# Experts' output products of a round packed into five passes over TensorE's column groups, two of them right behind the third part

**Profile.** How to read it: one execution, slowest core, us unless ns; L and a number is a source line. 1 busy time by engine, 2 the same in 40 slices (tenths; PEclk the granted TensorE clock), 3 DMA queues, 4 the chain that set the end, 5 groups by cost and what they waited for, 6 DMA issues and landing times.

```text
span 2313.6 us, 32308 instructions
## 1 busy us (share of the span) xinstructions
PE 2231.5 (96%) x13715; PEld 1461.1 (63%) x13715; DVE 666.5 (29%) x1414; ACT 332.8 (14%) x863; POOL 10.2 (0%) x36
## 2 busy tenths in 40 slices
PE   6999999999899999999999999999999999899999
PEld 5666777776666654555445455456577766667776
DVE  5762133353300011001101111235322136842222
ACT  3211000312100000000000000112211131431111
POOL 1000000000000000000000000000000000000000
PEclk8999999999899999999999999999999999799999
DMA  9744577510899979998999899922233445013430
GB/s 404 318 190 179 191 300 313 213 55 1 338 425 398 375 284 424 422 425 352 422 425 425 352 423 423 397 109 109 82 133 140 163 164 196 24 53 139 161 139 18
DMA packets 55698, 584.44 MB, mean 253 GB/s; under 512 B 6288, under 2 KB 6800, under 8 KB 8720
## 3 DMA queue, kind: packets, MB, share of 16 engines
q1 hardware_dynamic: 54576, 579.53, 61.8%
q10 hardware_dynamic: 992, 3.02, 0.4%
HBM read 581.47 MB, written 1.05 MB: 252 GB/s over the span
## 4 chain that ended last, share of the span: by engine, by line
PE 91%; DVE 6%; ACT 2%; issue 1%; DMA 1%; DVEq 0%; SPq 0%; ACTq 0%
PE bank L945 20%; PE bank L1135 16%; PE bank L959 9%; PE bank L1154 7%; PE bank L742 6%; PE bank L768 6%; PE bank L910 5%; PE bank L1071 4%; PE bank L1165 3%; PE bank L1082 2%; PE bank L1098 2%; PE bank L1115 1%; PE bank L1189 1%; PE bank L1060 1%; PE bank L1145 1%
## 5 line engine op out<-in xcount | busy, mean ns | idle before, releaser
L945 PE MATMUL bank<-h_t,ring 128*128 128x256 f32 x2112 | 466.1, 379 | 0.0
L945 PEld LDWEIGHTS bank<-h_t,ring 128*128 128x128 f32 x2112 | 401.1, 190 | 80.0 <-issue 28.7
L1135 PE MATMUL bank<-ring,scr 128*32 128x256 f32 (+1 forms) x3696 | 342.8, 380 | 0.0
L1135 PEld LDWEIGHTS bank<-ring,scr 128*32 128x32 f32 (+1 forms) x3696 | 198.6, 121 | 128.7 <-issue 36.2
L959 PE MATMUL bank<-ring,proj 128*128 128x512 f32 x528 | 239.2, 596 | 0.2
L1918 DVE SCALAR_TENSOR_TENSOR proj<-bank,cols,proj 128x254 f32<-128x254 f32 (+1 forms) x176 | 76.7, 477 | 344.7 <-ACT proj L2797 339.6
L959 PEld LDWEIGHTS bank<-ring,proj 128*128 128x128 f32 x528 | 100.7, 191 | 101.3 <-issue 96.3
L2058 DVE TENSOR_TENSOR scr<-scr,bank 128x128 f32<-128x128 f32 x105 | 30.2, 287 | 427.8 <-ACT scr L2832 427.8
L742 PE MATMUL bank<-ring,h_t 128*128 128x384 f32 (+1 forms) x448 | 139.3, 472 | 0.2 <-DVE scr L2219 0.2
L768 PE MATMUL bank<-h_t,ring 128*128 128x256 f32 x576 | 129.1, 385 | 3.0 <-DVE proj L1757 3.0
L1154 PE MATMUL bank<-ring,proj 128*96 128x512 f32 x268 | 126.1, 601 | 0.0
(11 more groups left out here) (481 smaller groups left out, 2041.4 us busy)
## 6 DMA issues: line engine op xcount, KB each, us to landing
ring<-in_stream SPq DMA_DIRECT2D x316, 1536.0 KB, 9.6
scr<-in_stream SPq DMA_DIRECT2D x25, 1536.0 KB, 11.6
proj<-in_stream SPq DMA_DIRECT2D x24, 1536.0 KB, 11.5
x<-in_x ACTq DMA_DIRECT2D x1, 1024.0 KB, 5.6
ring<-in_stream SPq DMA_DIRECT2D x1, 1024.0 KB, 30.0
gate<-in_b_ada SPq DMA_DIRECT2D x2, 512.0 KB, 20.8
out<-x SPq DMA_DIRECT2D x4, 256.0 KB, 2.1
cols<-in_cols SPq DMA_DIRECT2D x1, 1014.5 KB, 23.8
```

Source lines behind the costliest of these rows:

```text
L945: last = mm(b[:, u * T:(u + 1) * T], w[:, u, k, :], h_t[:, k, :], start=(k == 0), stop=(k == KD - 1))
L1135: last = mm(bank[i % 3][row_:row_ + width, 0:2 * P].rearrange("p (u f) -> p u f", u=2), hg[:, k, lo:lo + width], w[s_][:, :, k, :], start= ...
```

**Timings so far.**

| | before |
|---|---|
| median of 3 runs | 2325.69 us |
| the profiled execution, its own time | 2315.41 us |
| its span | 2313.6 us |
| TensorE busy | 2231.5 us, 96% of the span |
| VectorE, ScalarE busy | 666.5 us, 332.8 us |
| granted TensorE clock, mean | 0.981 |
| chain of waits that ended last | PE 91%, DVE 6%, ACT 2% |
| hidden products (L1135), share of that chain | 16% |
| output products (L1154, L1165), share of that chain | 7%, 3% |

**Reference program.**

```python
def swiglu(x, w1, w3, w2):
    return (jax.nn.silu(x @ w1) * (x @ w3)) @ w2

def moe_swiglu(x, w_router, w1, w3, w2):
    ...
    top_val, top_idx = lax.top_k(logits, TOP_K)            # TOP_K = 2
    top_w = jax.nn.softmax(top_val, axis=-1)
    combine = jnp.sum(jax.nn.one_hot(top_idx, N_EXPERTS, dtype=jnp.float32) * top_w[..., None], axis=1)
    out = jnp.zeros_like(t)
    for e in range(N_EXPERTS):                             # 8; hidden width 3584
        out = out + combine[:, e:e + 1].astype(t.dtype) * swiglu(t, w1[e], w3[e], w2[e])
    return out.reshape(bn, s, d)
```

**Change tried.** Output products are cut into pieces of 32 columns, and four pieces, one for each group of 32 PSUM rows, make a pass. A heavy set needs three pieces and a light one two, so the 20 pieces of a round are five passes. The fourth row group of banks 4 and 5 now holds rows of the light expert, whose sum is spread over more rows than before; the weights of the scatter (`wpick`) repeat its columns to match. Banks 6 and 7 are begun by a product with a column broadcast, once for each pair (all 128 rows; column 0 of `iota8`, which is zero). Turn 1 goes ahead of the third hidden product, turn 3 directly behind turn 2. The readout of banks 4 and 5 now waits for the last set of the pair. VectorE's order in a round is as it was.

```diff
+LAST_OF = {4: ((5, False), (6, True)), 6: ((6, False), (5, True))}
...
-                def output_packed(p, r, s_):
-                    n = set_at(p, 2 * r, s_)
-                    pe.wait_ge(sems("turn_out"), turns_before(p, r) + LAST_PART[s_] + 1)
...
+                def output_pass(p, r, pieces, freed):
+                    for hh in range(2):
+                        for i, (s_, off, b0, row_) in enumerate(pieces):
+                            last = mm(bank[b0 + hh][row_:row_ + 32, :],
+                                      act_cols[:, COL_OF[s_] + off:COL_OF[s_] + off + 32],
+                                      slot(set_at(p, 2 * r, s_))[:, 2 * KD * P + hh * 512:2 * KD * P + (hh + 1) * 512],
+                                      start=(r == 0 and b0 == 4 and pieces[0][0] == 0),
+                                      stop=(r == ROUNDS - 1 and (pieces[0][0], row_ == 96) in LAST_OF[b0]))
+                            if hh and i in freed:
+                                release(last, set_at(p, 2 * r, s_))
+
+                def turned_out(p, r, i):
+                    pe.wait_ge(sems("turn_out"), turns_before(p, r) + i + 1)
+
+                def outputs_of(p, r, h, l, upper):
+                    turned_out(p, r, max(LAST_PART[h], LAST_PART[l]))
+                    if r == 0 and h == 0:
                         pe.wait_ge(sems("scatter_out"), 4 * p)
...
+                        for hh in range(2):
+                            mm(bank[6 + hh][:, :], ident[:, :], iota8[:, 0:1].to_broadcast([P, 512]),
+                               start=True, stop=False)
+                    output_pass(p, r, [(h, 32 * k, 4, 32 * k) for k in range(3)]
+                                + [(l, 32, 4, 96) if upper else (l, 0, 6, 96)], (2,) if upper else (2, 3))
+
+                def outputs_rest(p, r):
+                    turned_out(p, r, 4)
+                    output_pass(p, r, [(6, 0, 6, 0), (6, 32, 6, 32), (7, 0, 6, 64), (7, 32, 4, 96)], (1, 3))
...
                         hidden_packed(p, r, 0)
                         if r:
-                            output_pair(p, r - 1, 6)
+                            outputs_rest(p, r - 1)
                         else:
                             scatter(p - 1)
                         hidden_packed(p, r, 1)
                         turn_packed(p, r, 0)
+                        turn_packed(p, r, 1)
                         hidden_packed(p, r, 2)
-                        output_packed(p, r, 0)
-                        turn_packed(p, r, 1)
+                        outputs_of(p, r, 0, 2, True)
+                        outputs_of(p, r, 1, 2, False)
                         hidden_packed(p, r, 3)
                         turn_packed(p, r, 2)
-                        output_packed(p, r, 1)
                         turn_packed(p, r, 3)
-                        output_pair(p, r, 2)
                         hidden_packed(p, r, 4)
                         if r == ROUNDS - 1 and p < N_HEAVY - 1:
                             gather(p + 1)
-                        output_packed(p, r, 4)
-                        output_packed(p, r, 5)
+                        outputs_of(p, r, 4, 3, True)
+                        outputs_of(p, r, 5, 3, False)
                         turn_packed(p, r, 4)
...
                    # VectorE, behind the rounds of a pair
-                    n = n0 + 4 * (QUADS * p + QUADS - 1) + 1
+                    n = n0 + 4 * (QUADS * p + QUADS - 1) + (3 if p >= N_FULL else 1)
                     dve.wait_ge(sems(f"free{slot_of[n]}"), use_of[n] + 1)
...
-                        c = cap_of(p)
-                        v.tensor_copy(yg_h[0:c, hs], bank[4 + hh][0:c, :]).then_inc(sems("yg_out"), 1)
+                        v.tensor_copy(yg_h[:, hs], bank[4 + hh][:, :]).then_inc(sems("yg_out"), 1)
```

More of the change, by code:

```diff
@@ L118, in turns_before, with weights_picked @@
     return QUADS * N_FULL + 5 * (ROUNDS * (p - N_FULL) + r)
+LAST_OF = {4: ((5, False), (6, True)), 6: ((6, False), (5, True))}
+def weights_picked(p):
+    return 4 * N_FULL + 8 * (p + 1 - N_FULL) if p >= N_FULL else 4 * (p + 1)
 def cap_of(p):
@@ L1145, in turn_packed @@
                     nc.tensor.transpose(bank[3][:, 0:P], act_u[i % 3], ident[:, :]).then_inc(sems("turn_full"), 1)
-                def output_packed(p, r, s_):
-                    n = set_at(p, 2 * r, s_)
-                    pe.wait_ge(sems("turn_out"), turns_before(p, r) + LAST_PART[s_] + 1)
-                    if r == 0 and s_ == 0:
-                        pe.wait_ge(sems("scatter_out"), 4 * p)
[L1153 to L1170, removed]
+                def output_pass(p, r, pieces, freed):
[8 more added lines that the diff above has]
+                                release(last, set_at(p, 2 * r, s_))
@@ L1172, in spread_turns @@
+                def outputs_rest(p, r):
+                    turned_out(p, r, 4)
+                    output_pass(p, r, [(6, 0, 6, 0), (6, 32, 6, 32), (7, 0, 6, 64), (7, 32, 4, 96)], (1, 3))
                 def spread_turns(p):
-                    pe.wait_ge(sems("wpick_ready"), 4 * (p + 1))
+                    pe.wait_ge(sems("wpick_ready"), weights_picked(p))
                     for u in range(2):
@@ L1187, in scatter @@
                             for u, yg in ((0, yg_h), (1, yg_l)):
-                                rows_ = slice(0, P if u else cap_of(p))
-                                last = mm(bank[4 + 2 * t + hh][:, :], spread[rows_, u, t * P:(t + 1) * P],
-                                          yg[rows_, hh * 512:(hh + 1) * 512], start=(u == 0), stop=(u == 1))
+                                last = mm(bank[4 + 2 * t + hh][:, :], spread[:, u, t * P:(t + 1) * P],
+                                          yg[:, hh * 512:(hh + 1) * 512], start=(u == 0), stop=(u == 1))
                             last.then_inc(sems("scatter_full"), 1)
@@ L1258, in moe @@
                     else:
-                        output_pair(p, ROUNDS - 1, 6)
+                        outputs_rest(p, ROUNDS - 1)
                 scatter(N_HEAVY - 1)
@@ L2029, in wpicks, with weights @@
                 def wpicks(p):
+                    def weights(t, c, dst, src):
+                        v.tensor_scalar(dst, src, rplace[:, t, c:c + 1], rcomb[:, t, c:c + 1], ALU.is_equal, ALU.mult
+                                        ).then_inc(sems("wpick_ready"), 1)
                     for t in range(NT):
[L2032 to L2038, removed]
+                        c, w_ = N_HEAVY + p, cap_of(p)
+                        weights(t, p, wpick[:, t, 0:w_], iota_s[:, 0:w_])
+                        if p >= N_FULL:
+                            weights(t, c, wpick[:, t, w_:CAP], iota_s[:, 32:CAP_L])
+                            weights(t, c, wpick[:, t, CAP:CAP + CAP_L], iota_s[:, 0:CAP_L])
+                        copies = slice(CAP + CAP_L if p >= N_FULL else CAP, 2 * CAP)
+                        each = 32 if p >= N_FULL else CAP_L
+                        weights(t, c, wpick[:, t, copies].rearrange("p (i s) -> p i s", i=2),
+                                iota_s[:, 0:each].unsqueeze(1).to_broadcast([P, 2, each]))
                 def gathered(p):
```

**Outcome.** The kernel now needs 1.2% more time.

The changed kernel took 2349.84 us (median of 4 runs, 2342.89 to 2362.92) against 2327.01 us for the kernel before in the same runs: a ratio of 1.012, with a 95% interval of 1.009 to 1.0151. It is slower by 1.2%.

What follows compares the result with a forecast made beforehand. TensorE was taken to bound the packed rounds. Rounds longer by 0.8 us (17 us over 21), 5 us for beginning banks 6 and 7 and about 1 us for the later readout summed to 23 us: 2348 us, range 2331 to 2362.

Steps and rivals of the forecast that it cites:

- The removed pass: Packed rounds on TensorE: five output passes instead of the equivalent of six, removing about 1.75 us a round.
- four pieces of 32 columns run as one: Output passes on TensorE: four 32-column pieces should run side by side, as one; a pass before cost 1.79 us.
- Three exposed handoffs: Turns 1 and 3 lose 0.8 us each, the first pass behind part 2 0.95 us, awaiting VectorE's copies: 2.55 us.
- A round longer by 0.8 us: Each packed round on TensorE grows by 0.8 us, so 21 rounds by 17 us; 23 us with per-pair extras.
- the products that begin banks 6 and 7: Once for each pair, beginning these banks adds one pass, 5 us in all.
- the later last readout: At the last pair's end, reading out later adds about 1 us.
- The weight stream stays just behind: Packed rounds: eight 1536 KB sets at 425 GB/s take 29.6 us, under the new round of 30.3 us.
- the other side: Packed rounds: handoffs stay hidden, 21 times 1.75 us less 5 us gives 2294 us; chance of over 0.5% faster 0.08.

**Why the prediction was right, and where a step of it was wrong.**

The main cause of the measured outcome is exposed handoffs. The change took one of six output passes out of each round and put three waits in: in each of 21 rounds TensorE stands still 0.75, 0.90 and 0.73 us for a copy of VectorE, 50.1 us in all. The kernel went from 2327.0 to 2349.8 us (ratio 1.012, 1.009 to 1.0151). The prediction was 2348 us, in a range of 2331 to 2362.

- **The removed pass, 1.75 us a round.** The traces give 8.85 us for the five passes of a round against 10.55 us for the six equivalents before: 1.70 us. The step held, and so did the claim under it, that four pieces of 32 columns run as one.
- **Three exposed handoffs, 2.55 us a round.** The mechanism held in all three places. Adding TensorE's stretches of a round, the turns cost 1.83 us more than they did before and the pass waits 0.90 us: 2.73 us. The two runs that isolate them agree. With six passes as before and only the turns put where the change has them, the kernel took 2360.1 us against 2324.4, 36 us more. In the changed kernel with nothing but VectorE's copy of the second turn put ahead of the third part's multiply, a round fell from 30.55 to 29.57 us and the kernel took 2329.1 us against 2324.4. The loss at the pass was thus one of order on VectorE, with no work added anywhere.
- **A round longer by 0.8 us, 23 us in all.** A round grew by 1.07 us. With 21 of them (22.5 us), 1.9 us in each of the three pairs for the products that begin banks 6 and 7 (5.7 us, where 5 were forecast) and 0.8 us for the later last readout, the sum is 29.0 us, against 28.9 us in the traces between the first and the last scatter. The mis-sized term is the handoff, 2.55 us where it was 2.73: a turn that waits started 1.06 to 1.08 us behind the turn ahead of it, where the sum had about 1.0. The forecast sum was 23 us in all, and the medians differ by 22.8 us. That they agree so closely is in part luck: the profiled executions differ by 27.5 us, and executions of the kernel before alone lie from 2317 to 2332 us.
- **The weight stream stays just behind.** True of the changed kernel: no wait for weights is in its trace, at 418 GB/s.
- **The step that failed, in the forecast's price of the other side: "the handoffs are hidden after all and only the removed pass counts", 2294 us.** It priced hidden handoffs without the stream. With all turns covered and five passes, the kernel took 2332.9 us against 2324.4 (ratio 1.0041, 1.0018 to 1.0064), so hiding every handoff does not even win back the time of before. TensorE's own round is then 28.2 us, but the 8 sets of weights of a round (1536 KB each) take 29.7 us at 424 GB/s, and 25.4 us of waits for weights took the place of the handoffs. That the stream is what holds it was shown by fetching only two thirds of each set, and then no wait for weights is left: 2299.2 us against 2321.7 (ratio 0.9897, 0.9866 to 0.9927), where the same cut left the kernel before at 2323.7 us (ratio 1.0). The number was in sight beforehand: the kernel before moved 425 GB/s with its DMA engines always busy, and its round of 29.48 us was already that of the stream. The Trainium skill, "Perfetto Trace Analysis", section "Roofline", puts the ceiling of a lone core's 16 DMA engines at about 435 GB/s; the 423 to 425 GB/s of these rounds agree with that.

The kernel with every turn covered even loses 8 us between the first and the last scatter against the kernel before, 657.0 against 648.7 us. With two thirds of the bytes it takes 626.8 us there, so TensorE's own work had fallen by 21.9 us, with the 1.9 us more in each pair that begin banks 6 and 7 already in it. The waits for weights put 25.4 us back. In two places, behind waits of 2.77 and 2.14 us, TensorE also ran part of some 20 us at its lower clock, and a hidden product took 5.36 us there instead of 3.67: 3.4 us for both.

The stream holds the rounds, not the stage as a whole. The 168 sets of the 21 rounds would take 623 us at 424 GB/s (an estimate), less than any of these kernels needs. But where one pair follows another the stream stands still, as all nine slots are full: in the covered kernel it moved 14 GB/s from 852 to 868 us. Its passes start later in a pair than before (20.4 us behind the scatter against 14.5), so it also frees the first slots later. Whether five passes in an order that frees them sooner would win is not shown.

**What to carry to other kernels.**

Before filler work between a product and its consumers is moved, follow the chain over all engines, including what stands ahead of each consumer in its own in-order queue: here a handoff of 0.9 us, exposed in three places, cost more a round than the removed pass gave, and exchanging two VectorE instructions took 20 of 29 us away. Then compare the new round with every other stream that runs through it. Where TensorE's round (29.48 us) equals that of the weights (29.6 us at 425 GB/s), taking work from TensorE alone did not shorten it in any of the three orders tried with five passes (30.55, 29.57 and 29.85 us); of the edits tried, only fewer bytes made the leaner round count. Last, look at where the stream stands still, as it does for some 16 us ahead of a pair's first output pass.

**What the runs showed of the hardware that was not expected.**

Behind two waits for weights, of 2.77 and 2.14 us, TensorE's granted clock fell in the kernel of five covered passes, to a mean of 0.91 over 20 us, which means part of it at 1.2 GHz; three waits of 0.7 to 0.9 us in every round of the changed kernel left it at 1.00 throughout. The length of a wait does not decide it alone: behind one of 2.66 us in the same kernel the clock stayed at 1.00 and the hidden product took its usual 3.67 us. The window around the longest wait:

```profile
1220.00:1240.00 20.00, 17.23 (x173) 9.30 (x167) 1.71 (x7) 0.83 (x3) 0.00 (x0) 0.91 0.96 406
```

The hidden product behind that wait took 5.36 us instead of 3.67, by TensorE's timeline, and the one behind the wait of 2.66 us stands first:

```profile
976.79 3.67 PE L1142 MATMUL bank<-ring,scr 128*64 128x256 f32 x32 [2.66 <-DMA ring<-in_stream]
...
1227.93 5.36 PE L1142 MATMUL bank<-ring,scr 128*64 128x256 f32 x32 [2.77 <-DMA ring<-in_stream]
```

A cut of the DMA traffic by a third, from 423 to 281 GB/s, changed nothing in TensorE's pace: 29.48 us a round with either.
